# Block kernel, one core: the sums of the down weights start after the z projection, the down stage's loads are reordered with a wait per block, and the final weighting is divided between VectorE and GpSimd

### What does this kernel compute?

```python
h = _rmsnorm(x, norm1_w) * (1 + scale1) + shift1       # scale, shift, gate from silu(c) @ w_ada
u = h @ w_in                                           # columns: p | z | xbc | dt | g_a | g_b
a_out, new_pool = _pool_mixer(p, ...)
b_out, new_conv, new_ssm = _ssd_mixer(z, xbc, dt_raw, ...)   # causal conv, chunked scan, gated norm
merged = jax.nn.sigmoid(g_a) * (a_out @ w_branch_a) + jax.nn.sigmoid(g_b) * (b_out @ w_branch_b)
x = x + gate1 * (merged @ w_out)
h2 = _rmsnorm(x, norm2_w) * (1 + scale2) + shift2
f = (jax.nn.silu(h2 @ w_ffn_gate) * (h2 @ w_ffn_up)) @ w_ffn_down
x = x + gate2 * f
...
y_prompt, y_sample = _rmsnorm(xp, final_norm_w), _rmsnorm(xs, final_norm_w)
```

### Which lines change?

The diff has three parts. GpSimd waits until all 48 products of the z projection are done before it begins the sums of the down weights. SyncE no longer waits for ten stores and then for all eleven before it loads activations: each `load_f` of the first four parts in the order of use waits for the store of its own piece, `load_down(2)` is issued ahead of the first two loads of the second part, and the wait for all stores stands before the loads of the residual. The final weighting of tiles 0, 1 and 2 goes to VectorE, inside its last unit and ahead of its work on the last product; tiles 3 and 4 stay with ScalarE (scale) and GpSimd (weighting), now after all five powers; tiles 5 to 9 stay with VectorE.

```diff
-    EARLY = 5
+    ON_DVE, ON_POOL = (0, 1, 2, 5, 6, 7, 8, 9), (3, 4)
...
             def load_f(n):
                 j, k = divmod(n, FP)
                 m = staged(n)
+                q = F_PART[j] // 4
+                if j < 4:
+                    sp.wait_ge(f_store[q], f_store_0 + 16 * (k + 1))
                 if m >= 4:
                     sp.wait_ge(f_lo, unstaged(m - 4) + 1)
...
             load_down(0)
             load_down(1)
-            sp.wait_ge(f_store[0], f_store_0 + 16 * (FP - 1))
             for n in range(FP - 1):
                 load_f(n)
-            for q in range(2):
-                sp.wait_ge(f_store[q], f_store_0 + 16 * FP)
+            load_down(2)
             for n in f_next(0):
                 load_f(n)
             for u in range(N_DOWN):
-                if u + 2 < N_DOWN:
+                if 3 <= u + 2 < N_DOWN:
                     load_down(u + 2)
                 for n in f_next(u + 1):
                     load_f(n)
+                if u == 8:
+                    sp.wait_ge(mm["down"], 1)
+                    for q in range(2):
+                        sp.wait_ge(f_store[q], f_store_0 + 16 * FP)
                 if 8 <= u < 13:
-                    sp.wait_ge(mm["down"], 1)
                     load_x2(2 * u - 16)
                     load_x2(2 * u - 15)
...
-            for t in range(EARLY, 10):
-                sp.wait_ge(f_dve, t - EARLY + 1)
+            for n, t in enumerate(ON_DVE):
+                sp.wait_ge(f_dve, n + 1)
...
             wd3 = A["w_ffn_down"][0].rearrange("(k q p) (h n) -> k p q h n", q=2, p=P, h=2)
+            pool.wait_ge(mm["z"], 48)
             for k in range(FP):
...
             pool.wait_ge(fw_in, 16)
-            for t in range(EARLY):
+            for t in range(5):
                 final_power(t)
+            for n, t in enumerate(ON_POOL):
                 o, L = FINAL[t]
-                pool.wait_ge(f_scaled, NCH + t + 1)
+                pool.wait_ge(f_scaled, NCH + n + 1)
                 pool.tensor_tensor(fx[t][0:L, :, :], fx[t][0:L, :, :], final_w[0:L, :, :], ALU.mult).then_inc(f_pool, 1)
-                pool.wait_ge(f_pool, t + 1)
+                pool.wait_ge(f_pool, n + 1)
                 pool.dma_start(yo_p[o:o + L, :].rearrange("t (f c) -> t f c", c=P), fx[t][0:L, :, :]).then_inc(f_store[0], 16)
-            for t in range(EARLY, 10):
+            for t in range(5, 10):
                 final_power(t)
...
                 for e in turns_at(u - 1):
-                    if last_half(e) and TURNS[e][2] < EARLY:
+                    if last_half(e) and TURNS[e][2] in ON_POOL:
                         final_scaled(TURNS[e][2])
...
                 for e in turns_at(u - 1):
                     final_var(e)
-            dve.wait_ge(fw_in, 16)
-            for t in range(EARLY, 10):
+                if u == N_DOWN - 1:
+                    dve.wait_ge(fw_in, 16)
+                    for t in ON_DVE[0:3]:
+                        final_weighted(t)
+            for t in ON_DVE[3:]:
                 final_weighted(t)
```

More of the change, by code:

```diff
@@ L636, in _ @@
                 sp.dma_start(dst.rearrange("t (f c) -> t f c", c=P), fx[t][0:L, :, :]).then_inc(out_sem, 16)
-            sp.wait_ge(out_sem, 16 * (10 - EARLY))
+            sp.wait_ge(out_sem, 16 * len(ON_DVE))
         @block.gpsimd
@@ L828, in _ @@
             pool.wait_ge(fw_in, 16)
-            for t in range(EARLY):
+            for t in range(5):
                 final_power(t)
+            for n, t in enumerate(ON_POOL):
                 o, L = FINAL[t]
-                pool.wait_ge(f_scaled, NCH + t + 1)
+                pool.wait_ge(f_scaled, NCH + n + 1)
                 pool.tensor_tensor(fx[t][0:L, :, :], fx[t][0:L, :, :], final_w[0:L, :, :], ALU.mult).then_inc(f_pool, 1)
-                pool.wait_ge(f_pool, t + 1)
+                pool.wait_ge(f_pool, n + 1)
                 pool.dma_start(yo_p[o:o + L, :].rearrange("t (f c) -> t f c", c=P), fx[t][0:L, :, :]).then_inc(f_store[0], 16)
-            for t in range(EARLY, 10):
+            for t in range(5, 10):
                 final_power(t)
-            for sem, n in [(f_store[0], 2 * FP + EARLY), (edge_store[0], 4), (edge_store[1], 4), (tails_out, 2), (ptail_out, 2)]:
+            for sem, n in [(f_store[0], 2 * FP + len(ON_POOL)), (edge_store[0], 4), (edge_store[1], 4), (tails_out, 2), (ptail_out, 2)]:
                 pool.wait_ge(sem, 16 * n)
```

### What does the profiler show before the change?

The page is one execution under the profiler, slowest core; times in us unless marked ns, Lnnn a source line. Parts: engine busy times, 40 slices in busy tenths (PEclk is TensorE's granted clock), DMA queues, the critical chain, the costliest instruction groups (busy, mean ns, idle before and its releaser), DMA issues.

```text
span 2272.7 us, 37698 instructions
## 1 busy us (share of the span) xinstructions
PE 2125.9 (94%) x14544; PEld 2040.5 (90%) x14544; DVE 1387.4 (61%) x2072; ACT 747.2 (33%) x1249; POOL 325.1 (14%) x302
## 2 busy tenths in 40 slices
PE   4989999999899999998989899999999999989996
PEld 2989999999789999988989798779999999989996
DVE  2688655555476667667667545557676666554554
ACT  4322223232344443433111424223322323323454
POOL 1143420000011111122220000001112112110004
PEclk9999999999899999999999999999999999999998
DMA  7578743332566566735322343434223223257753
GB/s 261 165 260 286 256 133 98 95 86 84 173 206 202 179 203 187 229 103 176 90 83 96 114 150 113 152 113 167 102 72 124 90 71 124 98 171 229 219 150 121
DMA packets 356019, 342.56 MB, mean 151 GB/s; under 512 B 16403, under 2 KB 315605, under 8 KB 352079
## 3 DMA queue, kind: packets, MB, share of 16 engines
q1 hardware_dynamic: 290304, 240.35, 34.5%
q0 software_dynamic: 12272, 59.01, 6.9%
q10 hardware_dynamic: 53343, 41.84, 5.7%
HBM read 241.50 MB, written 99.65 MB: 150 GB/s over the span
## 4 chain that ended last, share of the span: by engine, by line
PE 77%; DVE 9%; issue 7%; DMA 2%; ACT 2%; POOL 1%; ACTq 1%; SPq 0%; DVEq 0%; POOLq 0%
PE PS L1359 26%; PE PS L1718 18%; PE PS L1537 11%; PE PS L1758 8%; PE PS L1663 3%; PE PS L1523 3%; PE PS L1516 1%; PE PS L1444 1%; PE PS L1690 1%; DVE pool_s L2156 1%; PE PS L1504 1%; DVE ada_sum L1844 1%; DMA d_raw<-in_w_ffn_down 1%; DMA x<-h_s 1%; DMA bc_head<-in_d_skip 1%
## 5 line engine op out<-in xcount | busy, mean ns | idle before, releaser
L1359 PE MATMUL PS<-act_a_hi,w_hi 128*128 128x368 f32 (+1 forms) x1296 | 432.3, 334 | 22.2 <-DVE acc L2185 15.5
L1359 PE MATMUL PS<-act_a_hi,w_lo 128*128 128x368 f32 (+1 forms) x1296 | 428.8, 331 | 0.0
L1359 PE MATMUL PS<-act_a_lo,w_hi 128*128 128x368 f32 (+1 forms) x1296 | 428.4, 331 | 0.0
L1359 PEld LDWEIGHTS PS<-act_a_hi,w_hi 128*128 128x128 f32 x1296 | 247.5, 191 | 32.1 <-issue 24.8
L1787 DVE TENSOR_TENSOR w_lo<-w_raw,w_hi 128x1024 fp32r<-128x1024 f32 x94 | 120.9, 1286 | 249.8 <-ACT w_hi L849 249.5
L1359 PEld LDWEIGHTS PS<-act_a_lo,w_hi 128*128 128x128 f32 x1296 | 247.7, 191 | 0.0
L1359 PEld LDWEIGHTS PS<-act_a_hi,w_lo 128*128 128x128 f32 x1296 | 247.3, 191 | 0.0
L1758 PE MATMUL PS<-f_slot,d_hi 128*128 128x272 f32 x1232 | 206.9, 290 | 10.6 <-DVE d_lo L2453 10.6
L1537 PE MATMUL PS<-act_a_hi,w_hi 128*128 128x368 f32 (+1 forms) x576 | 195.2, 339 | 3.8 <-ACTq L1022 3.8
L1537 PE MATMUL PS<-act_a_lo,w_hi 128*128 128x368 f32 (+1 forms) x576 | 191.0, 332 | 0.0
L1537 PE MATMUL PS<-act_a_hi,w_lo 128*128 128x368 f32 (+1 forms) x576 | 190.5, 331 | 0.0
(11 more groups left out here) (315 smaller groups left out, 4530.9 us busy)
## 6 DMA issues: line engine op xcount, KB each, us to landing
w_raw<-in_w_in SPq DMA_DIRECT2D x64, 512.0 KB, 5.3
f_raw<-f_s SPq DMA_DIRECT2D x76, 272.0 KB, 5.4
acs_in<-acs_c SPq DMA_DIRECT2D x36, 512.0 KB, 5.8
ada<-in_w_ada SPq DMA_DIRECT2D x16, 1024.0 KB, 6.6
gp_s<-gp ACTq DMA_DIRECT2D x24, 544.0 KB, 4.5
f_s<-g_val POOLq DMA_DIRECT2D x11, 1088.0 KB, 4.9
wd_sums<-in_w_ffn_down POOLq DMA_DIRECT2D x11, 1024.0 KB, 5.5
s_w<-wd_sums POOLq DMA_DIRECT2D x11, 1024.0 KB, 4.8
```

The costliest lines, as they stand in the source:

```text
L1359: e = pe.matmul(PS[:, n, 0:w], wt[a], at_[b][:, o:o + w], start=(k == 0 and q == 0), stop=(k == len(steps) - 1 and q == 2))
```

### How long did it take before?

| | |
|---|---|
| time, three runs | 2274.97, 2282.26, 2403.5 us; median 2282.26 us |
| the profiled execution | 2274.39 us, span 2272.7 us, mean granted clock 0.978 |
| TensorE busy | 2125.9 us (94%) |
| VectorE busy | 1387.4 us (61%) |
| ScalarE busy | 747.2 us (33%) |
| GpSimd busy | 325.1 us (14%) |
| chain that ended last | PE 77%, DVE 9%, issue 7%, DMA 2% |

### What happened to the run time?

Faster: a run takes 1.1% less time than it did.

The changed kernel took 2255.65 us (median of four runs, 2249.99 to 2258.5) against 2281.34 us, a ratio of 0.9894 with a 95% interval of 0.986 to 0.9927: 1.1% faster. The median of the kernel before counts one execution in the slower state, 2403.5 us, which the ratio leaves out (the other three took 2274.97 to 2282.26 us). The profiled execution took 2249.99 us, span 2248.3 us, where the one before had 2272.7 us.

What follows compares the result with a forecast made beforehand. TensorE was taken to bound the kernel nearly everywhere; 4 + 12 + 3 = 19 us off the profiled 2274.4 us gave about 2256, set at 2257 us because the median run lay some us higher, range 2245 to 2271 us.

Steps and rivals of the forecast that it cites:

- 4 us from the z projection: z projection: moving the sums of the down weights away takes away traffic; counted as 4 us of TensorE's 9.2 us idle.
- 12 us from the start of down: Start of down: third weight block loaded ahead of the store waits saves 10 us, and about 2 us of lowered clock.
- 3 us from the ending: Ending: TensorE waits 5.6 us for ScalarE's last scaling; three tiles on VectorE free ScalarE earlier, counted as 3 us.
- looks bound by VectorE's own sums of w_ada, which stay: z projection: the longest stop is put down to VectorE's own work, which the change leaves, so only 4 us are counted.
- Beside the convolutions the sums are free: Convolutions (to 566 us): sums from 281 end near 493; DMA is 0.35 busy, VectorE has 137 us to spare; no cost.
- The way to a slower kernel: Beside the convolutions: sums stretch from 19 to over 31 us a piece, run past 620, delay scan's first masks; about 2290 us.
- With the load ahead of those waits the block is ready before the second unit ends: Start of down: loading the third weight block before SyncE's last store waits (until 2015) removes TensorE's idle time, 10 us.
- the 0.7 us "given back": Ending: VectorE's three weightings need 3 x 1.24 = 3.7 us in 2.99 us of idle time, losing 0.7 us.

### Why the forecast of about 1% was right, and which of its terms were not

Forecast were 2257 us, 1.1% under the median, as 4 us from the z projection, 12 us from the start of down and 3 us from the ending. Measured were 2255.65 us, ratio 0.9894 (0.986 to 0.9927); in the profiled executions 8.6, 11.9 and 1.6 us, and 2.5 us that no term had (0.3 us were given back, 24.4 in all).

That the forecast lies so near the measured median is partly luck. The terms add up to 19 us, 5.4 too few. They were taken off the profiled execution's 2274.4 us (which gives 2255.4, not 2256), and 1 us was added for the median, although the median then known, 2282.26 us, lay 7.9 us above that execution. Off that median the terms give 2263 us, 0.8% less and not 1.1%.

**The main cause.** TensorE is full in most of the kernel, and the change removes two stops of it. The larger is at the start of the down stage. Before, SyncE's queue stood until all eleven stores of the last FFN stage had landed (2015 us), and TensorE waited 10.1 us for the third weight block and came back at a lower clock (0.91 on the mean of these 42 us, 1.00 in the kernel after); 11.9 of the 24.4 us were gained there. With only a wait for each load's own piece put in, the kernel took 2262.8 us against 2275.73, ratio 0.9946: 12.9 us, as much as the whole of this part. The second is in the z projection: with only the sums of the down weights moved, it took 2266.06 us, ratio 0.9958. The two ratios together make 0.9904, and the changed kernel measured 0.9894.

**The z projection: right way, mis-sized, 8.6 us instead of 4.** The step that failed was that the longest stop "looks bound by VectorE's own sums of w_ada, which stay". The sums of w_ada stay, but VectorE does them faster when GpSimd's additions don't run beside them. Its scalar_tensor_tensor took up to 1586 ns before and never over 484 after (median 474 and 478), and its tensor_scalar up to 1450 and 354. TensorE's wait for these sums fell from 11.0 to 4.7 us. The two lines are of the kernel before:

```profile
L1844 DVE SCALAR_TENSOR_TENSOR ada_sum<-ada,silu_c,ada_sum x224: 466/474/1586, 82.8 to 264.8; 128x256 f32<-128x256 f32 x112
```

```profile
PE PS L1401 <- DVE ada_sum L1844: 11.0, 2, 7.5
```

For the same 284 instructions of the stage VectorE was busy 137.9 us before, 119.4 after, and 119.7 with the additions taken out and the loads and stores left early. Of the 8.6 us, TensorE's shorter stops are 6.3 (12.2 us idle before, 5.9 after), its higher mean clock (0.97 to 0.99) is 2.1, and the rest lay ahead of the stage.

With the additions taken out and the loads and stores left early, the first of TensorE's two stops was as short as in the kernel after (3.6 us, before 7.5), though the convolutions began at 277.3 us; with the additions left and the traffic nearly taken out, TensorE waited 15.9 us and the convolutions began at 285.9. With both early they began at 279.0 to 281.3 us in three profiled executions, with both late at 272.6 to 273.7 in three. So the additions are a sufficient cause, and the traffic costs a part of its own: 3.7 to 4.7 us where it ran without the additions, denser than in the kernel before. How the 8.6 us divide between the two, and what the traffic held up, was not measured.

The Trainium skill, page "SBUF — State Buffer", section "Who interferes with whom", says that VectorE and GpSimd share one pair of ports as an exclusive lock, which a VectorE instruction with two inputs in SBUF or in a two-port mode and a GpSimd instruction that reads SBUF hold for a whole instruction. The trace agrees: the longest scalar_tensor_tensor is 1112 ns over its median of 474, and the longest tensor_scalar 1105 ns over its median of 345, both near one addition (median 1292 ns) and not a proportion of their own length.

**Beside the convolutions the sums are free: right.** The same additions hold VectorE up there too (148 to 170 us busy), but it had 137 us to spare, and TensorE's run took 284.9 us before and after. The way to a slower kernel, pieces stretched past 31 us that hold up the scan's masks, did not come: the pieces became shorter, 17.9 instead of 19.3 us apart, and the last one was stored from 463 us on, where 493 had been counted.

**The start of down: right size, wrong part named.** The forecast gave the gain to the weight load moved ahead: "With the load ahead of those waits the block is ready before the second unit ends". With that move alone the kernel took 2271.66 us, ratio 0.9976, and TensorE still waited 6.3 us for the third block. The block's load was issued at 2005 us, 17 us ahead of the loads of those activations that were still to come; ScalarE, which copies in the order of its program, stood for 14.9 us at two activation copies ahead of it, whose loads stood behind the last stores until 2022 us. With the finer wait alone and the loads in their old order ScalarE copied the block at 2005 us (before at 2023) and the gap was gone.

**The ending: mis-sized, 1.6 us instead of 3.** The term that failed is the 0.7 us "given back": it took VectorE's weightings as 1.24 us each. ScalarE was indeed free earlier (it stood 6.3 us before its last scaling), but VectorE's three weightings took 8.46 us instead of 3.7, because they stood for GpSimd's two multiplications of 2.4 us, and VectorE came to the last product 2.5 us late, not 0.7. Without these two multiplications the three took 3.68 us, TensorE's wait fell from 4.25 to 1.78 us, and the ending was 2.3 us shorter. The 4.78 us between 8.46 and 3.68 are the two multiplications' 2.40 and 2.37: it looks like the same mutual hold as in the z projection.

**What stays open.** The 2.5 us between the convolutions and the scan. Of these, 1.1 us lie ahead of the load of acs_in at the head of the scan, and 1.4 us in that load (6.5 us before, 5.1 after; 5.35 to 6.25 in the other runs). From the start of the convolutions to the first long product of the scan it took 313.6 to 315.1 us in the four profiled executions with GpSimd's additions early, and 312.6 to 312.9 in the four without early additions. So the time goes with the early additions, but the last of these ends some 260 us before the scan, and no run shows how they would reach it. No cause is claimed.

### What carries over to other kernels?

Where a queue waits for everything, ask for each load what it needs, and follow each consumer engine's own program order as well: a load moved forward gains little while the engine that uses it stands at an earlier instruction. Work "moved to the idle engine" isn't free for VectorE if the engine is GpSimd: place GpSimd's elementwise work beside a stage where VectorE has time to spare, and count up to one GpSimd operation more for each VectorE operation that it can meet. Price a stop from the busy engine's best durations and not from its mean, or its contention looks like its own work.

### What did the hardware show beyond the forecast?

- The hold goes both ways, and GpSimd's side is the longer: before, an addition took up to 8361 ns (median 1292), and one of 5.80 us began at 139.98 us, within a string of VectorE's scalar_tensor_tensor that ran on undisturbed to 144.67; the addition ended 1.1 us after that. Beside the convolutions the longest was 2230 ns.
- Small operations suffer most in proportion: beside the late sums VectorE's copy of 128x6 took up to 1265 ns (median 168).
- TensorE's clock in the last transposes was different after a longer and a shorter stop: after 4.25 us without work the twenty transposes took 4.50 us at a granted clock of 0.50 (the 1.2 GHz level), after 1.78 us they took 2.39 us at 1.00 (2.4 GHz). Two windows show it, first of the kernel after, then of the changed kernel without GpSimd's weightings.

```profile
2232.10:2236.70 4.60, 4.50 (x20) 3.91 (x20) 2.76 (x4) 2.24 (x7) 0.00 (x0) 0.50 0.14 57
```

```profile
2235.70:2238.20 2.50, 2.39 (x20) 2.12 (x20) 1.70 (x3) 0.89 (x3) 0.00 (x0) 1.00 0.30 120
```
